# Eight state-update rounds instead of four, and a reordered start, in a hybrid decoder step on one core

### What is the reference?

```python
states = jnp.einsum('bclgn,bclgep->bcgepn', Bc, X * decay_states[..., None])
states = jnp.concatenate([init_state.reshape(b, G, E, P, N)[:, None], states], axis=1)
new_states = jnp.einsum('bgezc,bcgepn->bzgepn', decay_chunk, states)
prev_states, final = new_states[:, :-1], new_states[:, -1]
...
y = jnp.concatenate([y_ssd, o], axis=-1) @ w_out      # output projection
hp = hp + m
hp = hp + channel_mixer(rmsnorm(hp, norm_ffn[l]), *ffn_w)   # 32 experts, top 4
```

### What does the change do?

It has five parts. The store of new states goes in eight rounds of two PSUM banks (4 and 5) instead of four rounds of four banks, each followed by four VectorE operations of half the size. The prompt's last state is turned later, in the second half of the output projection of tile 0, and its VectorE and ScalarE work is moved behind that of the first rounds. TensorE no longer waits for it before the first round. At the kernel's start all eight `first_tokens` turns go ahead of the turn of the norm's row factors, where two came behind. The load of the constants is issued ahead of the first weight load instead of behind it. One `conv_out` step moves ahead of projection tile 26.

```diff
--- before.py
+++ after.py
@@ -200,8 +200,9 @@
     steps.extend(("exp", i) for i in range(4, 8))
     steps.extend([("silu", 10), ("silu", 11), ("conv_out", 0)])
     steps.extend(("pv", t) for t in range(3))
+    steps.append(("conv_out", 1))
     proj(26)
-    steps.extend([("conv_out", 1), ("ptrans", 4), ("ptrans", 5), ("conv_out", 2), ("p_score", 0)])
+    steps.extend([("ptrans", 4), ("ptrans", 5), ("conv_out", 2), ("p_score", 0)])
     back(24)
     proj(27)
     steps.extend([("ptrans", 6), ("ptrans", 7), ("dt", 0), ("sums", 1)])
@@ -256,7 +257,7 @@
 CHUNK_ORDER = (2, 0, 1)
 CHUNK_TURN = {c: i + 1 for i, c in enumerate(CHUNK_ORDER)}
 BATCHES = [(2, 0)] + [(c, hb) for c in range(2) for hb in range(4)]
-ROUNDS = [(g, half) for half in range(2) for g in range(G)]
+ROUNDS = [(g, half, pair) for half in range(2) for g in range(G) for pair in range(2)]
 ITEM_AT = {item: n for n, item in enumerate(ITEMS)}
 
 
@@ -559,6 +560,7 @@
         def _(sp):
             sp.dma_start(h[:, 0:2, :], a["x_prompt"][0].rearrange("(i p) d -> p i d", p=P)).then_inc(sem("x_in"), 16)
             sp.dma_start(h[0:NS, 2, :], a["x_sample"].rearrange("b t d -> (b t) d")).then_inc(sem("x_in"), 16)
+            sp.dma_start(consts[:, 2 * P:], a["consts"][:, 2 * P:]).then_inc(sem("const_in"), 16)
             w_in = a["w_in"][0].rearrange("(k p) c -> p k c", p=P)
             w_out = a["w_out"][0].rearrange("(k p) c -> p k c", p=P)
 
@@ -608,15 +610,13 @@
                     grp, t = item[1] // TILES_V, item[1] % TILES_V
                     dst, src = d3(slot(s), AW), a["cache_win_v"][0, 4 * grp:4 * grp + 4, LATE + t * P:LATE + t * P + P].rearrange("b p h e -> p b (h e)")
                 sp.dma_start(dst, src).then_inc(sem(f"slot_full{s}"), 16)
-                if n == 0:
-                    sp.dma_start(consts[:, 2 * P:], a["consts"][:, 2 * P:]).then_inc(sem("const_in"), 16)
 
             sp.wait_ge(sem("M_ready"), len(BATCHES))
             sp.dma_start(d3(slot(w_out_slot(LAST_W_OUT)), D), w_out[:, 2 * LAST_W_OUT:2 * LAST_W_OUT + 2, :]).then_inc(sem(f"slot_full{w_out_slot(LAST_W_OUT)}"), 16)
 
             def store_states(half):
 
-                sp.wait_ge(sem("state_new"), 8 * half + 8)
+                sp.wait_ge(sem("state_new"), 16 * half + 16)
                 for b in range(4 * half, 4 * half + 4):
                     sp.dma_start(o["ssm_sample"][b].rearrange("h p n -> (h p) n").rearrange("(g p j) n -> p g (j n)", g=G, j=4),
                                  state[:, b].rearrange("p g j n -> p g (j n)")).then_inc(sem("ssm_s_out"), 16)
@@ -785,7 +785,7 @@
 
             b1_parts = sem("b1_parts")
             pool.wait_ge(b1_parts, 1)
-            pool.wait_ge(sem("state_new"), 9)
+            pool.wait_ge(sem("state_new"), 17)
             nc.gpsimd.tensor_tensor(b1s[0:96], b1s[0:96], b1p[0:96], ALU.subtract).then_inc(b1_parts, 1)
             pool.wait_ge(b1_parts, 3)
             nc.gpsimd.tensor_tensor(b1s[64:96], b1s[64:96], b1_mid[64:96], ALU.subtract).then_inc(b1_parts, 1)
@@ -1038,15 +1038,15 @@
                 nc.scalar.activation(b1p[32:64], b1_mid[32:64], ACT.Copy).then_inc(b1_parts, 1)
                 nc.scalar.activation(b1p[64:96], b1s[64:96], ACT.Copy).then_inc(b1_parts, 1)
 
-            act.wait_ge(sem("turned_ps"), 1)
-            nc.scalar.activation(d3(fin_nat, 512), ps[:, 6:8, :], ACT.Copy).then_inc(sem("read_act"), 1)
-            act.wait_ge(sem("read_act"), 1)
-            act.dma_start(o["ssm_prompt"].rearrange("(j h) p n -> (h p) j n", j=8), d3(fin_nat, N)).then_inc(sem("fin_out"), 16)
             act.wait_ge(sem("b1_rows_in"), 48)
             act.wait_ge(sem("st_ps"), 2)
             act.wait_ge(sem("Bm_ready"), 2)
             nc.scalar.activation(b1p[0:96], b1s[0:96], ACT.Copy).then_inc(b1_parts, 1)
             mixT_evac(1, 1)
+            act.wait_ge(sem("turned_ps"), 1)
+            nc.scalar.activation(d3(fin_nat, 512), ps[:, 6:8, :], ACT.Copy).then_inc(sem("read_act"), 1)
+            act.wait_ge(sem("read_act"), 1)
+            act.dma_start(o["ssm_prompt"].rearrange("(j h) p n -> (h p) j n", j=8), d3(fin_nat, N)).then_inc(sem("fin_out"), 16)
             b1_rest()
 
             act.wait_ge(b1_parts, 6)
@@ -1437,12 +1437,12 @@
 
             def new_states(turn):
 
-                g, half = ROUNDS[turn]
+                g, half, pair = ROUNDS[turn]
                 dve.wait_ge(sem("decayed_act"), 1)
                 dve.wait_ge(sem("fs_ps"), turn + 1)
                 for b in range(4 * half, 4 * half + 4):
-                    old = state[:, b, g]
-                    nc.vector.scalar_tensor_tensor(old, old, edx[:, 8 * g + b:8 * g + b + 1], ps[:, 4:8, N * (b % 4):N * (b % 4) + N],
+                    old = state[:, b, g, 2 * pair:2 * pair + 2]
+                    nc.vector.scalar_tensor_tensor(old, old, edx[:, 8 * g + b:8 * g + b + 1], ps[:, 4:6, N * (b % 4):N * (b % 4) + N],
                                                    ALU.mult, ALU.add).then_inc(sem("state_new"), 1)
 
             def add_carried():
@@ -1603,17 +1603,21 @@
             scale_tile(2)
             add_diagonal(1)
             gated(1, 3)
-            last_state()
             mixT_evac(2, 0)
+            new_states(0)
             mix_scales([(2, 4)], 3)
             scale_tile(1)
-            new_states(0)
             new_states(1)
+            last_state()
+            new_states(2)
             add_mixed(0, 0)
             mixT_evac(1, 0)
-            new_states(2)
+            new_states(3)
+            new_states(4)
+            new_states(5)
             mixT_evac(1, 2)
-            new_states(3)
+            new_states(6)
+            new_states(7)
             add_mixed(0, 1)
             tokens_to_lanes(0, 0, 1)
             tokens_to_lanes(0, 1, 2)
@@ -1750,7 +1754,7 @@
                 nc.tensor.matmul(ps[:, 7, 0:TOK], dts[:, 0:P], dts, start=True, stop=True)
             pe.wait_ge(sem("ident_in"), 16)
             pe.wait_ge(sem("x_in"), 32)
-            for k in range(6):
+            for k in range(KT):
                 first_tokens(k)
             pe.wait_ge(sem("rstd_rows_ready"), 1)
             pe.wait_ge(sem("xnT_act"), 1)
@@ -1761,8 +1765,6 @@
             pe.wait_ge(sem("xnT_act"), 2)
             nc.tensor.transpose(ps[:, 1, 0:28], rows_small[0:28, 0:P], ident[0:28, 0:28])
             nc.tensor.matmul(ps[:, 1, 32:112], const("ones")[0:1, :], rows_small[0:1, P:P + 80], start=True, stop=True).then_inc(sem("vecs_to_lanes"), 1)
-            for k in range(6, KT):
-                first_tokens(k)
 
             dA = dts[:, 48:96]
 
@@ -2035,16 +2037,16 @@
 
             def new_states(turn):
 
-                g, half = ROUNDS[turn]
+                g, half, pair = ROUNDS[turn]
                 if turn:
                     pe.wait_ge(sem("state_new"), 4 * turn)
                 else:
                     pe.wait_ge(sem("Xs_ready"), 1)
                     pe.wait_ge(sem("Bm_ready"), 2)
                     pe.wait_ge(sem("yd_out"), 3)
-                    pe.wait_ge(sem("read_act"), 1)
-                for j in range(4):
-                    last = nc.tensor.matmul(ps[:, 4 + j, :], Xs[NS * j:NS * j + NS, g, :],
+                for u in range(2):
+                    j = 2 * pair + u
+                    last = nc.tensor.matmul(ps[:, 4 + u, :], Xs[NS * j:NS * j + NS, g, :],
                                             Bm[NS * j:NS * j + NS, g, 4 * half:4 * half + 4, :].rearrange("p b n -> p (b n)"), start=True, stop=True)
                 last.then_inc(sem("fs_ps"), 1)
 
@@ -2183,17 +2185,18 @@
                 pe.wait_ge(sem("mix_ready"), 3)
                 mix_turn(2, 0)
 
-            mixed(0, 0, natural, {2: lambda: diagonal(8), 4: sample_rows, 6: last_state, 8: lambda: new_states(0), 11: lambda: new_states(1)})
+            mixed(0, 0, natural, {2: lambda: diagonal(8), 4: sample_rows, 5: lambda: new_states(0), 8: lambda: new_states(1), 11: lambda: new_states(2)})
 
             def before_1():
                 pe.wait_ge(sem("mix_ready"), 4)
                 mix_turn(1, 0)
 
-            mixed(0, 1, natural, {0: before_1, 2: lambda: mix_turn(1, 1), 4: lambda: new_states(2), 6: lambda: mix_turn(1, 2), 8: lambda: new_states(3)})
+            mixed(0, 1, natural, {0: before_1, 1: lambda: new_states(3), 2: lambda: mix_turn(1, 1), 3: lambda: new_states(4), 4: last_state,
+                                  5: lambda: new_states(5), 6: lambda: mix_turn(1, 2), 7: lambda: new_states(6), 9: lambda: new_states(7)})
 
             pe.wait_ge(sem("h_mixed"), 1)
             h_turn(0, 0)
-            pe.wait_ge(sem("state_new"), 4 * len(ROUNDS))
+            pe.wait_ge(sem("read_act"), 1)
             wait_mixT(pe, 2, 0)
             for k in range(0, 12, 2):
                 if k == 4:
@@ -2207,6 +2210,7 @@
             wait_mixT(pe, 1, 0)
             wait_mixT(pe, 1, 1)
             wait_mixT(pe, 1, 2)
+            pe.wait_ge(sem("state_new"), 4 * len(ROUNDS))
 
             def first_router():
```

### What did one profiled run look like?

How to read it: one execution, slowest core, us unless ns; L and a number is a source line. 1 busy time by engine, 2 the same in 40 slices (tenths; PEclk the granted TensorE clock), 3 DMA queues, 4 the chain that set the end, 5 groups by cost and what they waited for, 6 DMA issues and landing times.

```text
span 1246.4 us, 14638 instructions
## 1 busy us (share of the span) xinstructions
PE 1207.9 (97%) x5758; PEld 517.3 (42%) x5758; DVE 357.0 (29%) x732; ACT 240.9 (19%) x492; POOL 49.2 (4%) x46
## 2 busy tenths in 40 slices
PE   9999999999999999999999999999999999999997
PEld 6777665544333333333433333333333333333332
DVE  2467325674412121303212121303031221212122
ACT  2014435523211102011111102011111111111103
POOL 0000033421000000000000000000000000000000
PEclk9999999999999999999999999999999999999999
DMA  9677566089899999999999999999999999999995
GB/s 293 205 256 250 201 233 243 1 278 357 340 419 424 429 427 428 429 428 429 428 429 429 429 429 429 428 428 427 429 428 428 429 429 428 429 429 428 428 428 243
DMA packets 64366, 463.68 MB, mean 372 GB/s; under 512 B 7704, under 2 KB 25268, under 8 KB 38380
## 3 DMA queue, kind: packets, MB, share of 16 engines
q1 hardware_dynamic: 62206, 459.16, 89.6%
q10 hardware_dynamic: 1582, 2.22, 0.5%
q0 software_dynamic: 544, 1.84, 0.4%
HBM read 455.95 MB, written 7.24 MB: 372 GB/s over the span
## 4 chain that ended last, share of the span: by engine, by line
PE 76%; DMA 20%; DVE 2%; ACT 1%; issue 1%; SPq 0%; DVEq 0%; ACTq 0%
PE ps L2332 28%; DMA ring<-in_w 20%; PE ps L2356 12%; PE ps L1820 10%; PE ps L2270 5%; PE ps L2124 3%; PE ps L2262 2%; PE ps L2254 2%; PE ps L2256 1%; PE ps L2320 1%; PE ps L1863 1%; PE ps L2340 1%; PE ps L1839 1%; PE ps L1897 1%; PE ps L1990 1%
## 5 line engine op out<-in xcount | busy, mean ns | idle before, releaser
L2332 PE MATMUL ps<-ring,own 128*64 128x512 f32 x1536 | 340.0, 593 | 10.4 <-DMA ring<-in_w 10.4
L2332 PEld LDWEIGHTS ps<-ring,own 128*64 128x64 f32 x1536 | 112.0, 137 | 223.6 <-issue 194.9
L2356 PE MATMUL ps<-ring,own 128*64 128x512 f32 x768 | 171.3, 594 | 4.8 <-ACT own L1093 4.6
L1692 DVE TENSOR_SCALAR own<-ps 128x512 f32<-128x512 f32 x32 | 22.1, 692 | 531.7 <-PE ps L2332 531.7
L1820 PE MATMUL ps<-own,ring 128*128 128x288 f32 x512 | 130.2, 407 | 0.0
L2332 PE MATMUL ps<-own 128*64 128x512 f32 x512 | 115.9, 592 | 2.3 <-DMA own<-in_w 2.3
L1820 PEld LDWEIGHTS ps<-own,ring 128*128 128x128 f32 x512 | 94.7, 189 | 29.3 <-issue 4.1
L2356 PEld LDWEIGHTS ps<-ring,own 128*64 128x64 f32 x768 | 56.0, 137 | 111.3 <-issue 109.9
L2270 PE MATMUL ps<-own 128*128 128x512 f32 x180 | 88.5, 617 | 0.0
L1099 ACT ACTIVATE own<-ps 64x512 f32<-64x512 f32 x60 | 35.5, 592 | 206.5 <-PE ps L2356 205.8
L1683 DVE TENSOR_TENSOR own<-ps,own 128x512 f32<-128x512 f32 x34 | 21.9, 686 | 172.5 <-PE ps L2278 172.5
(11 more groups left out here) (371 smaller groups left out, 968.3 us busy)
## 6 DMA issues: line engine op xcount, KB each, us to landing
ring<-in_w SPq DMA_DIRECT2D x143, 2048.0 KB, 29.5
own<-in_w SPq DMA_DIRECT2D x48, 2048.0 KB, 28.1
ring<-in_w_in SPq DMA_DIRECT2D x16, 1024.0 KB, 7.7
ring<-in_cache_win_k SPq DMA_DIRECT2D x8, 1024.0 KB, 6.2
ring<-in_cache_win_v SPq DMA_DIRECT2D x8, 1024.0 KB, 5.0
ring<-in_w_out SPq DMA_DIRECT2D x6, 1024.0 KB, 11.2
ring<-in_state_ssm SPq DMA_DIRECT2D x8, 512.0 KB, 6.7
out_ssm_sample<-ring SPq DMA_DIRECT2D x8, 512.0 KB, 10.5
```

The source lines that it names most:

```text
L1692: nc.vector.tensor_scalar(xg_o, hid[:, 0], LIMIT, None, ALU.min).then_inc(sem("glu_ready"), 1)
L2332: last = nc.tensor.matmul(ps[C * half:C * half + C, 1 + m, :], xT[:, k, C * u:C * u + C], rows[:, D * half + 512 * m:D * half + 512 * m + ...
L2356: last = nc.tensor.matmul(ps[C * half:C * half + C, 4, :], gT[:, (k % 4) * P + C * (k // 4):(k % 4) * P + C * (k // 4) + C], rows[:, 512 * ...
```

### How fast was the old version?

| what | before |
|---|---|
| time, median of 3 runs (lowest to highest) | 1250.83 us (1248.2 to 1254.14) |
| the profiled execution: its own time, its span in the trace | 1248.2 us, 1246.4 us |
| granted TensorE clock, mean | 0.999 |
| TensorE busy | 1207.9 us (97%) |
| VectorE, ScalarE, GpSimd busy | 357.0, 240.9, 49.2 us |
| moved by DMA | 463.68 MB, mean 372 GB/s |
| moved by DMA in the stretch from 400 to 1200 us | 428 GB/s |
| the constants' load that is moved | 531 KB, 11.5 us from issue to landing |
| chain that ended last | PE 76%, DMA 20%, DVE 2%, ACT 1% |

### What did the forecast say?

Bound by the expert stage's DMA weight stream, whose steady part starts when TensorE has consumed the first expert rows. Terms +1.1 - 1.5 + 3.2 = +2.8 us gave 1253.5 us, range 1248.5 to 1257.5 us.

### Faster or slower?

Change in run time: +0.51%.

| | before | after |
|---|---|---|
| time, median (lowest to highest) | 1251.15 us (1248.2 to 1254.14), 6 executions | 1257.37 us (1255.13 to 1261.73), 6 executions |
| ratio after / before | | 1.0051, 95% interval 1.0028 to 1.0075 |
| the profiled execution: its own time, its span | 1248.2, 1246.4 us | 1260.86, 1258.6 us |
| granted clock of the profiled execution | 0.999 | 0.994 |

The account below looks back on a forecast made before the run.

Parts of the forecast that it names:

- Step 1: End of the span: expert weights stream at 428 GB/s, so moving TensorE's entry there moves the end by as much.
- Step 2: Kernel start: the factor turn behind two more token turns of 0.55 us each delays the first projection, +1.1 us.
- Step 3: Output projection: eight rounds of 0.95 us for four of 1.1 us, +3.2 us; idle time filled, -1.5 us.
- Step 4: Ahead of projection tile 26: the moved conv_out step was counted as 0.
- The rival that was thought strongest: Output projection: rounds waiting for VectorE's halves delay the router's rows, 5 us more lost, 1258.5 us; no chance given.

### Why was the prediction wrong: three costs of TensorE, one of them mis-sized and one counted as nothing?

**The outcome.** The kernel became 6.2 us slower, by 0.51% (interval 0.28% to 0.75%); the forecast was 2.8 us slower, inside half a per cent. The main cause is the split of the state update into eight rounds of two PSUM banks: with the state part of the change alone the kernel took 1.0029 of its time before (1.0018 to 1.0041), 3.0 us at equal clock. Then come a TensorE stall of 1.9 us at the moved conv_out step (a turn of the convolution's state for its store) and 1.1 us at the start. The first two stand in the trace of after as 2.99 and 1.91 us; the third, 1.08 us, is read from the kernel with the token turns moved alone, as TensorE's clock was low at the start of after. In sum they are 5.98 us, and brought to the same granted clock, after was 5.9 us slower than before. The times of the three parts built alone, at equal clock, are 3.0, 1.4 and 0.8 us, 5.3 us in sum; the 0.6 us between is not clear of the scatter (about 0.4 us standard error).

**Step 1, what sets the end: right.** The prediction said that a later entry to the expert stage moves the end by as much, since the steady weight stream starts from TensorE's first expert rows. In the traces the entry moved from 322.17 to 333.94 us, by 11.77 us, and the span by 12.2 us; in the profiles of six kernels with parts or variants of the change the entry came 2.9 to 6.1 us later and the span grew by the same within 0.7 us. The later stores and early weight loads stayed hidden: the last of the early units that waits for a store was issued at 306.96 us, 27 us ahead of the entry.

**Step 2, the start: right in size.** The prediction put +1.1 us on the turn of the norm's row factors, which comes behind two more token turns. With the token turns moved alone the first projection came 6.38 us after the first token turn, where it had been 5.30 us: +1.08 us (0.9 us of the time, at equal clock). TensorE now idles 1.11 us ahead of the first projection, in the place that the two token turns had filled. The constants' load, ahead of the first weights, added nothing to it (6.39 us with both).

**Step 3, the state rounds: right in mechanism, wrong in size.** A state round is a set of matmuls of 32 rows each, one for each PSUM bank. The prediction estimated 0.95 us for a round of two banks from 1.14 us for one of four, as fewer groups of rows save little. They save nothing, the round took the same:

```profile
L2049 PE MATMUL ps<-own 32*128 32x512 f32 x32 | 9.0, 640 | 0.0
```

That is 32 instructions in 9.0 us of busy time for eight rounds, against 4.6 us for four before. Measured start to start it is 1.06 us, so the term is 8 x 1.06 - 4 x 1.07 = +4.2 us and not +3.2 us, and a further 0.5 us went into the matmuls and turns beside the rounds, which take 0.1 us longer for each side on which they meet a round. With eight rounds and the old order the stretch grew by 4.74 us. TensorE's idle 1.55 us ahead of the turn of the prompt's last state was given back as forecast: the new order made it 1.75 us shorter. Net +3.0 us where the prediction had +1.7 us.

The reason is which side of the round was cut. Its four matmuls lie in four row groups of the array that run at the same time; dropping two of them leaves two groups idle and the other two streaming their 512 columns for as long. With the same eight rounds in the same places, but all four groups streaming 256 columns, a round took 0.65 us from its start to the next matmul's, and the stretch was 3.31 us shorter. So 3.31 of the 4.74 us are the idle groups, and the other 1.43 us come with the number of rounds:

```profile
L2053 PE MATMUL ps<-own 32*128 32x256 f32 x64 | 5.7, 426 | 0.0
```

The Trainium skill's page "TensorE: Matmul & The Clock Gate", in "Why this matters for your kernels", says that a single matmul of 32 rows takes the time of one of 128 rows and that the gain of small ones is only that they run together. By that rule, two groups cost what four do, and the traces agree: 1.13 and 1.14 us.

**Step 4, the conv_out step counted as 0: wrong.** The prediction put the conv_out step that moves ahead of projection tile 26 at nothing and gave no reason. All conv_out steps and the turns of finished projection tiles share PSUM bank 2, and a conv_out step waits until ScalarE has copied out the one before it. ScalarE runs its list in order, and that copy stands behind four exponentials, a table load and four SiLU activations. In the old order a projection tile of 4.1 us lay between the two steps and hid this. The chain of waits of after shows it (start, length, what):

```profile
145.41 0.46 DVE ring L1254
145.97 1.86 ACT ring L942 x8
147.85 1.28 ACT L928
150.11 0.49 ACT ring L964
150.73 0.62 PE ps L1932 x4
```

The four exponentials end at 147.83 us, and the last row but one is the copy. The step could not begin until 150.73 us, and TensorE, in order as well, could not take the projection tile behind it. With that move alone TensorE idled 1.92 us at this place and the kernel took 1.0013 of its time before (1.0004 to 1.0022). For one link of this chain the Trainium skill's page "ScalarE: Activation LUTs", in "What ACT_TABLE_LOAD costs", gives 1283 ns for the load itself; the trace agrees, with 1.28 us. The page adds a drain, for 2.66 us in all; here the last exponential's work ended 0.02 us before the load began, and the first SiLU began 1.29 us after that, so no such drain is seen, and the load held ScalarE for 1.28 us.

**Step 5, the clock, not in the prediction.** In the profiled execution of after TensorE ran at 1.2 GHz from about 11 to 20 us, which cost some 3.9 us there (4.94 us lost at the start less 1.08), and for part of 324 to 328 us, which cost 1.1 us. With these 5 us the span is 12.2 us longer and not 6. Of the rest, 0.8 us is the first token turn, which waits for the sample tokens to land and began at 8.41 us, where it was 7.58 us before and 7.18 to 8.01 us in the six other kernels. Whether the constants' load ahead of the weights has a part in that is not shown: with both changes at the start it began at 7.71 us, with the token turns alone at 7.42 us. The lower clock is no firm part of the loss: the same fall stands in profiles of kernels with the old start (granted clock 0.57 and 0.74 from 10 to 15 us), and two executions of after at a clock of 0.999 took 1255.1 and 1255.4 us, against a median of 1248.8 us of the 14 executions of the kernel before at 0.999 or more. Over all executions the mean clock was 0.9961 after and 0.9976 before. At 1.05 us for each 0.001, which 51 executions of the kernel before show, this is 1.6 us between the means. Whether the new start makes the fall likelier is not settled: with the start alone the mean clock was 0.9963 against 0.9975, with the token turns alone 0.9973.

**Of the forecast as a whole:** the direction was right (its sum makes 1253.6 us from the 1250.83 us it started from, where it says 1253.5 us), and the two missing terms (1.3 us of the state part and 1.9 us of the conv_out step) carried the time over the half per cent. The range, 1248.5 to 1257.5 us, ended 0.1 us above the median, so it held it barely, and by luck: the room above the forecast was given for a stall that did not come. "Slower by over 0.5%", to which it gave a chance of 0.11, is what came, by 0.01%, and the interval of the ratio reaches to both sides of that line. The rival that was thought strongest, rounds that stall for VectorE, did not occur: the trace of after has no idle time ahead of any round, and VectorE's half took 1.66 us a round.

### What carries over to other kernels?

When work on row groups that run side by side is to be cut in two, cut the columns and keep all groups; halving the groups doubled the time of the whole here, from 4 x 1.14 to 8 x 1.13 us. The cut by columns was not free either: eight such rounds made the stretch 1.4 us longer than four whole ones. Before a step is moved ahead of a long one on an in-order engine, look up which buffer it writes, who empties that buffer, and what stands ahead of that on the emptying engine; the long step may have been what hid it. And compare the granted clock of the two profiled executions before any difference of spans is explained: here, by the estimate above, 5 of the 12.2 us between them were the clock.

### What did the runs show of the hardware that was not expected?

A set of row-group matmuls costs the same with two groups as with four (1.13 us for 2 x 512 columns, 1.14 us for 4 x 512), and with four groups of 256 columns 0.71 us; of the last, about 0.2 us does not go with the columns. Beside that, the full-height matmuls and turns on either side of such a set took 0.1 us longer each (two projection matmuls 1.72 us between turns, 1.91 us between two sets). TensorE's granted clock fell to its lower level for part of the time between 10 and 20 us of the span in six of eight profiles. It is recorded as 1.00 until then, but in the first microseconds that record does not fit the durations: in the profile of after the twelve matmul instructions of 288 columns that start at 1.20 us took 694 ns in the mean, where instructions of the same form took 706 ns at a granted clock of 0.50 and, in the profile of before, 408 ns at 1.00 between 13 and 20 us. So these most likely ran at the lower level too, whatever the record says. The mean granted clock of an execution varied from 0.994 to 1.000 for the kernel before (0.993 at the lowest for after), which goes with most of the spread of its times: 1.05 us for each 0.001, with a correlation of -0.94 over 51 executions.
